# Token-row squares and the first latent-query join moved; plain and rotary key tiles of a head counted apart

**Profile.** How to read it: one execution, slowest core, us unless ns; L and a number is a source line. 1 busy time by engine, 2 the same in 40 slices (tenths; PEclk the granted TensorE clock), 3 DMA queues, 4 the chain that set the end, 5 groups by cost and what they waited for, 6 DMA issues and landing times.

```text
span 627.1 us, 9005 instructions; the slowest of 8 cores (617.6 to 627.1 us)
## 1 busy us (share of the span) xinstructions
PE 588.4 (94%) x3402; PEld 453.2 (72%) x3402; DVE 334.2 (53%) x652; ACT 318.1 (51%) x617; POOL 151.7 (24%) x175
## 2 busy tenths in 40 slices
PE   6999899959999998999999999998999999999996
PEld 4788898949899876888888888998983333443631
DVE  3666664738787846554645746555540052654211
ACT  4566975756877745654655645555550112333100
POOL 0580310001000182460650832234331021110000
PEclk9999899969999999999999999999999999999999
DMA  8997879937776521101302126699999999999996
GB/s 218 308 293 227 238 198 267 287 113 199 216 200 204 168 77 59 67 1 68 99 3 78 56 59 177 173 284 327 311 303 325 332 311 313 333 334 315 332 329 206
DMA packets 38091, 131.85 MB, mean 210 GB/s; under 512 B 4256, under 2 KB 4768, under 8 KB 38048
## 3 DMA queue, kind: packets, MB, share of 16 engines
q1 hardware_dynamic: 36176, 124.88, 64.3%
q10 hardware_dynamic: 1872, 6.40, 3.7%
HBM read 130.74 MB, written 0.52 MB: 209 GB/s over the span
## 4 chain that ended last, share of the span: by engine, by line
PE 69%; DMA 13%; ACT 7%; DVE 6%; issue 2%; POOL 1%; SPq 0%; ACTq 0%; DVEq 0%
PE bank L1741 14%; PE bank L2112 10%; PE bank L1762 7%; PE bank L1764 7%; PE bank L1763 7%; PE bank L1745 6%; PE bank L2097 4%; DMA sq_raw<-in_xs 3%; DMA raw_c<-in_wob 3%; DMA raw_a<-in_wo 3%; DMA raw_a<-in_qup 2%; PE bank L2101 2%; DMA xk_raw<-in_xk 2%; PE bank L2009 2%; PE bank L1968 1%
## 5 line engine op out<-in xcount | busy, mean ns | idle before, releaser
L1162 DVE TENSOR_TENSOR low_a<-raw_a,high_a 128x1024 fp32r<-128x1024 f32 (+2 forms) x111 | 129.8, 1185 | 85.1 <-ACT high_a L736 83.1
L736 ACT ACTIVATE high_a<-raw_a 128x1024 fp32r<-128x1024 f32 (+2 forms) x117 | 114.4, 996 | 54.8 <-DMA raw_a<-in_wo 24.6
L1741 PE MATMUL bank<-xq,high_a 128*128 128x384 f32 x320 | 97.2, 370 | 3.3 <-DVE cq_raw L1197 2.4
L1745 PE MATMUL bank<-xq,low_a 128*128 128x192 f32 x320 | 78.6, 256 | 0.0
L1741 PE MATMUL bank<-qn,high_a 128*128 128x384 f32 x256 | 74.2, 361 | 3.1 <-POOL low_a L647 3.1
L1741 PEld LDWEIGHTS bank<-xq,high_a 128*128 128x128 f32 x320 | 61.6, 194 | 5.7 <-DVE cq_raw L1197 2.5
L1745 PE MATMUL bank<-qn,low_a 128*128 128x192 f32 x256 | 62.1, 252 | 1.0 <-DVE qn L1162 1.0
L1745 PEld LDWEIGHTS bank<-xq,low_a 128*128 128x128 f32 x320 | 62.6, 196 | 0.0
L1762 PE MATMUL bank<-high_a,c_hi 128*128 128x512 f32 x128 | 51.0, 398 | 1.1 <-DVE kr_l L1162 1.0
L1764 PE MATMUL bank<-high_a,c_lo 128*128 128x512 f32 x128 | 50.0, 391 | 0.0
L1741 PEld LDWEIGHTS bank<-qn,high_a 128*128 128x128 f32 x256 | 47.4, 188 | 3.6 <-issue 3.6
(11 more groups left out here) (298 smaller groups left out, 1162.9 us busy)
## 6 DMA issues: line engine op xcount, KB each, us to landing
raw_a<-in_gate SPq DMA_DIRECT2D x32, 512.0 KB, 4.9
raw_a<-in_wo SPq DMA_DIRECT2D x32, 512.0 KB, 6.7
raw_c<-in_bin SPq DMA_DIRECT2D x31, 512.0 KB, 9.0
raw_b<-in_bin SPq DMA_DIRECT2D x30, 512.0 KB, 9.3
raw_c<-in_wob SPq DMA_DIRECT2D x22, 512.0 KB, 15.1
raw_a<-in_qup SPq DMA_DIRECT2D x12, 512.0 KB, 5.2
raw_b<-in_kvw SPq DMA_DIRECT2D x10, 512.0 KB, 8.2
raw_b<-in_wob SPq DMA_DIRECT2D x10, 512.0 KB, 18.0
```

The source lines that it names most:

```text
L736: return nc.scalar.activation(dst, src, ACT.Copy)
L1162: return nc.vector.tensor_tensor(dst, src, high.bitcast(F32), ALU.subtract)
L1741: return nc.tensor.matmul(dst[:, 0:2 * WIN].rearrange("p (a w) -> p a w", a=2), w_hi[:, cols], both, start=first, stop=last)
L1745: return nc.tensor.matmul(dst[:, 0:WIN], w_lo[:, cols], highs, start=False, stop=False)
```

**Old kernel.**

- time, median of 3: 627.32 us (625.64 to 630.1)
- the profiled execution: time, span of its slowest core: 628.95 us, 627.1 us
- spans of the 8 cores: 617.6 to 627.1 us
- granted TensorE clock, mean: 0.986 to 0.992
- busy: TensorE, VectorE, ScalarE, GpSimd: 94%, 53%, 51%, 24%
- chain that ended last: TensorE, DMA, ScalarE, VectorE: 69%, 13%, 7%, 6%
- DMA: moved, mean rate: 131.85 MB, 210 GB/s

**Task.**

```python
def mla_mixer(h, cos, sin, w_in, g_qa, w_q_up, g_kva, w_kv_up, g_qn, g_kn, w_o):   # h = rms_norm(x, a_norm)
    c_q, c_kv, k_rope, gate = split(h @ w_in, [512, 1024, 1088])
    q = (rms_norm(c_q, g_qa) @ w_q_up).reshape(B, S, 16, 192)
    k_nope, v = split((rms_norm(c_kv, g_kva) @ w_kv_up).reshape(B, S, 16, 256), [128])
    k = concatenate([k_nope, k_rope for every head])            # 128 plain, 64 rotary
    q, k = rms_norm(q, g_qn), rms_norm(k, g_kn)
    q, k = (v[..., :128] with apply_rope(v[..., 128:]) for v in (q, k))
    o = dense_causal_attention(q, k, v)
    return (o * silu(gate)) @ w_o                               # then x = x + ...
# after it: shared_kv (rms_norm @ kv_w, key norm, rope), swa_mixer (q, gate = h @ w_in; 32 heads; @ w_o)
```

**Change tried.** The squares of the third and fourth token-row tiles move from after the latents into the first `cq` step, the later ones from gates 2, 4 and 5 to gates 3, 6 and 9, and the key means from gate 6 to gate 10. On ScalarE and VectorE the first latent-query chunk is copied out and joined before the rotary key's halves and join, and before the splits of that step. The first tanh waits for all squares. The three plain weight loads that are made once follow `wo` units 8, 9 and 10 in place of 14, 20 and 26. The semaphores `s_ktr`, `s_kh` and `s_kd` count a head's plain tile and its rotary tile one by one, and every wait on them is doubled or placed accordingly: the next plain transposes wait for `k_lo` alone, and scores begin at `k_lo` and wait for `kr_l` ahead of the rotary products.

```diff
--- before.py
+++ after.py
@@ -92,11 +92,10 @@
 PIECE = XK_UNITS + XQ_UNITS + SQ_RING
 SQUARES = [("xw", i) for i in range(4)] + [("xs", i) for i in range(2 * TT)]
 SQUARED_AT_KEY = {14: 2}
-SQUARED_AT_CQ = {}
-SQUARED_AT_GATE = {0: 6, 2: 8, 4: 10, 5: 12}
+SQUARED_AT_GATE = {0: 6, 3: 8, 6: 10, 9: 12}
 XK_AFTER = {0: 0, 1: 1, 2: 2, 4: 3, 5: 4, 6: 5, 8: 6, 10: 7, 12: 8}
 EARLY_AFTER = (12, 15, 18, 21, 24, 27)
-ONCE_AFTER = (14, 20, 26)
+ONCE_AFTER = (8, 9, 10)
 ONCE_AT, ONCE = 50, len(ONCE_AFTER)
 XQ_AFTER = {9: (0,), 10: (1,), 11: (2,), 13: (3,)}
 XQ_SPLIT = {10: 0, 11: 1, 12: 2, 14: 3}
@@ -673,7 +672,7 @@
                 nc.gpsimd.tensor_tensor(k_tok[:, :, at:at + NOPE], k_tok[:, :, at:at + NOPE], by,
                                         ALU.mult).then_inc(s_ksc, 1)
                 if h >= 2:
-                    pool.wait_ge(s_ktr, h - 1)
+                    pool.wait_ge(s_ktr, 2 * (h - 1))
                 if part < 2:
                     pool.wait_ge(s_rkr, 2 * g + part + 1)
                 nc.gpsimd.tensor_tensor(kr_s[:, h % 2, :, :], kr_tok[:, :, :], by_r, ALU.mult).then_inc(s_krs, 1)
@@ -846,8 +845,6 @@
             splits(unit("cq", KL))
             latents_high(2)
             latents_high(3)
-            rotary_halves()
-            input_squares(4)
 
             def table_sines():
                 for n, v in enumerate((sines, cosines)):
@@ -864,6 +861,8 @@
                 act.wait_ge(s_gm, b + 1)
                 if b:
                     act.wait_ge(s_gate, 1)
+                else:
+                    act.wait_ge(s_xsq, len(SQUARES))
                 nc.scalar.activation(th[:, :, :], gate[:, 8 * b:8 * b + 8, :], ACT.Tanh, scale=0.5).then_inc(s_th, 1)
 
             def head_pair_rotated(p):
@@ -892,13 +891,16 @@
                 square(cq_sq[:, j, :], cq_raw[:, j, :]).then_inc(s_cqsq, 1)
 
             for j in range(KL):
-                splits(end_cq(j))
+                if j:
+                    splits(end_cq(j))
                 second_half(N_CQ + j)
                 if j:
                     latent_queries_high(j - 1)
                 else:
+                    rotary_halves()
+                    splits(end_cq(j))
+                    input_squares(4)
                     rotary_squares()
-                input_squares(SQUARED_AT_CQ.get(j, 0))
                 if j == 1:
                     table_sines()
                 if j == 3:
@@ -938,10 +940,11 @@
                         splits(end_keys(g, t))
 
             def keys_high(h):
-                act.wait_ge(s_ktr, h + 1)
+                act.wait_ge(s_ktr, 2 * h + 1)
                 if h >= 2:
                     act.wait_ge(s_sc, 2 * h - 2)
-                copy(k_hi[:, h % 2, :], bank[1][:, :])
+                copy(k_hi[:, h % 2, :], bank[1][:, :]).then_inc(s_kh, 1)
+                act.wait_ge(s_ktr, 2 * h + 2)
                 copy(kr_h[:, h % 2, :], bank[0][:, :]).then_inc(s_kh, 1)
 
             def values(g):
@@ -1278,7 +1281,6 @@
 
             for j in range(KL):
                 latents_low(j)
-            rotary_joined()
 
             def rotary_keys():
 
@@ -1338,12 +1340,16 @@
                                                op1=ALU.mult).then_inc(s_gate, 1)
 
             for j in range(KL):
-                splits(end_cq(j))
+                if j:
+                    splits(end_cq(j))
                 if j == 3:
                     spread(F_X, P, 2)
                 join(N_CQ + j, cq_raw[:, j, :]).then_inc(s_pd, 1)
                 if j:
                     latent_queries_low(j - 1)
+                else:
+                    rotary_joined()
+                    splits(end_cq(j))
                 if j == 1:
                     latent_mean()
                     input_mean()
@@ -1357,7 +1363,7 @@
                 if j == 1:
                     dve.wait_ge(s_spread, 1)
                     nc.vector.tensor_copy(r_q[:, :], bank[2][:, 0:WIN]).then_inc(s_rq, 1)
-                if j == 6:
+                if j == 10:
                     key_means()
                 if j == 8:
                     gate_scaled(0)
@@ -1400,8 +1406,9 @@
                                                op0=ALU.mult, op1=ALU.add).then_inc(s_kmean, 1)
 
             def keys_low(h):
-                dve.wait_ge(s_kh, h + 1)
-                rest(k_lo[:, h % 2, :], bank[1][:, :], k_hi[:, h % 2, :])
+                dve.wait_ge(s_kh, 2 * h + 1)
+                rest(k_lo[:, h % 2, :], bank[1][:, :], k_hi[:, h % 2, :]).then_inc(s_kd, 1)
+                dve.wait_ge(s_kh, 2 * h + 2)
                 rest(kr_l[:, h % 2, :], bank[0][:, :], kr_h[:, h % 2, :]).then_inc(s_kd, 1)
 
             def values(g):
@@ -1922,7 +1929,7 @@
                     if t == 1 and g == 0:
                         query_sums(Q_CHUNKS // S_GRP - 1)
                     elif t == 1:
-                        pe.wait_ge(s_kd, A_GRP * g)
+                        pe.wait_ge(s_kd, 2 * A_GRP * g)
                     elif t == 0 and g:
                         pe.wait_ge(s_va, 2 * g)
                     elif t == 2 and g == 0:
@@ -1947,7 +1954,7 @@
                     elif t < 2:
                         pe.wait_ge(s_kc, TT * g + TT - (1 - t))
                         if t == 1:
-                            pe.wait_ge(s_kd, A_GRP * g + 3)
+                            pe.wait_ge(s_kd, 2 * (A_GRP * g + 3))
                     else:
                         pe.wait_ge(s_vd if t % 2 else s_va, 2 * g + 1)
 
@@ -1960,19 +1967,22 @@
 
                 pe.wait_ge(s_ksc, h + 1)
                 if h:
-                    pe.wait_ge(s_kd, h)
+                    pe.wait_ge(s_kd, 2 * h - 1)
                 if h % A_GRP == 3:
                     pe.wait_ge(s_vd, 2 * (h // A_GRP) + 2)
                 at = h % A_GRP * NOPE
                 for t in range(TT):
-                    nc.tensor.transpose(bank[1][:, t * P:(t + 1) * P], k_tok[:, t, at:at + NOPE], ident)
+                    mm = nc.tensor.transpose(bank[1][:, t * P:(t + 1) * P], k_tok[:, t, at:at + NOPE], ident)
+                mm.then_inc(s_ktr, 1)
                 pe.wait_ge(s_krs, h + 1)
+                if h:
+                    pe.wait_ge(s_kd, 2 * h)
                 for t in range(TT):
                     mm = nc.tensor.transpose(bank[0][:, t * P:(t + 1) * P], kr_s[:, h % 2, t, :], ident)
                 mm.then_inc(s_ktr, 1)
 
             def scores(h):
-                pe.wait_ge(s_kd, h + 1)
+                pe.wait_ge(s_kd, 2 * h + 1)
                 for t in range(2):
                     if h:
                         pe.wait_ge(s_max, 2 * h + t - 1)
@@ -1980,6 +1990,8 @@
                     dst = bank[2 + t][:, 0:n]
                     a, b = slice(t * OWN, t * OWN + P), slice(WIN + t * OWN, WIN + t * OWN + P)
                     three(dst, qn[:, h, a], qn[:, h, b], k_hi[:, h % 2, 0:n], k_lo[:, h % 2, 0:n], True, False)
+                    if t == 0:
+                        pe.wait_ge(s_kd, 2 * h + 2)
                     nc.tensor.matmul(dst, qr[:, h, a], kr_h[:, h % 2, 0:n], start=False, stop=False)
                     nc.tensor.matmul(dst, qr[:, h, a], kr_l[:, h % 2, 0:n], start=False, stop=True).then_inc(s_sc, 1)
```

**Outcome.** New time over old: 0.9872, so faster.

The changed kernel took 620.24 us (618.89 to 621.22, 4 runs) beside 628.71 us for the kernel before on the same chip (625.64 to 631.4): ratio 0.9872, 95% interval 0.9831 to 0.9914. It is faster, by 8.0 us from the ratio (628.71 x 0.0128), where 13.8 us had been forecast (627.32 - 613.5); 620.24 us lies just outside the range (608 to 620).

The account below looks back on a forecast made before the run. TensorE was taken to bound the first two thirds of the kernel, with DMA near full from the output projection on. Terms 9.5 + 2 + 3 + 0.5 = 15 us, about 14 kept, gave 613.5 us, range 608 to 620.

Parts of the forecast that it names:

- the squares' places: Gate stage: squares at gates 3, 6 and 9 remove 7.8 us of waiting and 1.7 us of low clock, together 9.5 us.
- The first latent-query chunk: Latent-query stage: earlier join gains 2 us of 4.1, part of the wait returning at the second weight tile's split.
- the wait should go: Gate stage: TensorE's 7.8 us wait for q_g vanishes, as gates 3, 6 and 9 have three gate chunks each.
- Attention: Attention stage: key tiles counted apart release plain transposes and scores sooner, gaining 3 us of 5.2 us of kr_l waits.
- The three early plain loads: Three plain loads move bytes into a stretch where DMA isn't yet full, gaining 0.5 us at most.
- should move forward whole: Tail of the kernel: later loads hang on buffers TensorE frees, so the tail moves earlier as a whole.
- The dangerous case: Gate 9: last squares stall ScalarE 7.8 us again, loads delay output-projection weights, attention gains are absorbed; about 631 us.

**Why the prediction was wrong in size.**

The direction was right, and the places were read right; one term of the sum, the squares' places, was mis-sized by a factor of about seven. Below, a core's mean span is the mean over the 8 cores and over a kernel's executions; the errors given are those of the differences.

**Main cause of the outcome.** The kernel became 7.0 us faster by a core's mean span (8.0 us by the ratio of the times, 0.9872), and most of it comes from two parts. The key tiles counted apart, alone, took the kernel to 624.81 us (ratio 0.9958) and a core's mean span down 3.1 us (error 0.4). The first latent-query chunk, joined early, alone brought 2.1 us (error 0.6; 624.95 us, ratio 0.9953). Which of the two is worth more isn't settled by these numbers. The new places of the squares, from which most had been expected, brought 1.3 us alone (error 0.4), while the kernel's own time showed no gain (626.86 us, ratio 0.9997, 0.9968 to 1.0026); with the old places put back in the changed kernel it lost 0.9 us (error 0.9). The three alone make 6.5 us, the whole change 7.0.

**The failed step: with the squares at gates 3, 6 and 9 "the wait should go", 7.8 us of it and 1.7 us of low clock, 9.5 us together.** The wait named did go, but another came in its place. In the gate stage TensorE waited for ScalarE's q_g (a query chunk scaled by its gain) for 6.5 us before and 0.7 us after, and for ScalarE's q_sq (a query chunk squared) for 0.4 us before and 4.3 us after (means of the 8 cores; the 7.8 us was the slowest core's). All its idle time from the first gate join to the last fell only from 8.6 to 6.2 us, and the time lost to the lower clock from 4.5 to 2.8 us, 1.7 us, which is the size forecast for the clock.

What the forecast left out is that the squares are still run. Each pair takes 2.2 us of ScalarE, and 3.1 us with the issue of the next two loads, ahead of the weight split and of the copies that release TensorE. At the old gates this time lay in part under the row loads and in part inside the stall; at gates 3, 6 and 9 it stands by itself. The steps between gate joins (VectorE adds up the two halves of a gate chunk; medians of the 8 cores) show it: gate 3 to 4 grew from 6.1 to 9.0 us, gate 6 to 7 from 7.9 to 10.9, gate 9 to 10 from 5.7 to 7.9, gate 10 to 11 from 8.8 to 9.6, together 8.7 us given back. With 12.5 us gained over gates 1 to 3 and 4 to 6 the stage is 3.8 us shorter. Up to gate 6 the gain is 9.9 us, near the forecast's 9.5, but that is partly luck of the pair of traces, as shown below.

That the cause is ScalarE's own time is shown by two runs. With the last two row loads cut to 16 KB each the step from gate 6 to 7 stayed at 10.9 us, so it isn't DMA traffic. With the last pair moved to gate 8 the step from gate 8 to 9 grew from 7.4 to 9.1 us and the next shrank from 7.9 to 6.0: the cost goes where the squares go. A kernel without these squares at all was not run, so the whole price of the squares is not measured.

At gate 9 the squares stand straight ahead of the first tanh and its table load. The chain of work on core 4 of the changed kernel (start, length, what; us):

```profile
156.49 0.33 ACT tmp L735
156.82 2.08 ACT sq_raw L777 x4
...
158.97 0.14 ACT L866
159.11 1.15 issue
160.26 0.81 ACT th L866
161.08 0.58 issue
161.66 0.56 ACT high_a L735
162.22 0.39 issue
162.60 0.75 ACT high_a L735
...
165.37 0.26 ACT q_sq L740
165.63 0.04 issue
165.67 0.53 PE bank L1863 x8
```

ScalarE runs squares, table load, tanh, and the splits and copies behind them without a pause, 8.8 us from 156.8 to 165.6, and TensorE's product with q_sq starts 40 ns after, 2.4 us late on each of the eight cores. The Trainium skill's page "PSUM — Partial Sum Buffer", section "Engine vs sequencer instructions", calls ScalarE's queue "strict FIFO"; by that, work placed ahead of a split delays it, and the trace agrees. The table load itself is 1.28 us in the trace, from 158.97 to 160.26 where the tanh starts. The Trainium skill's page "ScalarE: Activation LUTs", section "What ACT_TABLE_LOAD costs", gives 1.28 us for it as well, and 1.38 us of drain besides; the 0.07 us from the end of the squares' last piece (158.90) to the load leave no room for the drain here, so this part was measured otherwise in this kernel.

**From 3.8 to 1.3 us.** The pair of traces puts the stage at 3.8 us, the runs put the squares' places at 1.3 us. The trace of the kernel with that part alone shows 4.0 us too at the last gate, but it was the fastest of ten executions: its cores' mean span is 619.3 us where that kernel's mean is 620.6, and that of the profiled execution of before is 622.5 where the mean is 621.9. This accounts for 1.9 us (620.6 - 619.3 + 622.5 - 621.9). The other traces say the same. From the join of gate 0 to the last gate's the four profiled kernels with the squares at the old gates took 113.5, 112.0, 111.2 and 111.5 us, the five with them at gates 3, 6 and 9 took 109.7, 109.7, 109.7, 110.1 and 111.1 us: means 112.1 and 110.1, so 2.0 us. The kernel before is the longest of its four. Up to gate 6 the means differ by 8.3 us, and 6.3 us of it are given back. What is left between 2.0 and 1.3 us is within twice the error.

**The first latent-query chunk, 2 us counted of a 2.4 us wait and 1.7 us of low clock: right.** 2.1 us alone, 1.6 us (error 0.9) lost when undone. The mechanism was as told: the wait for the first join is gone, the clock stays full from 68 to 80 us, and a wait of 1.2 us for a weight split comes back (cores 4 and 7). The row loads of the gate stage also start some 4 us sooner, but that does not shorten the stall behind them: with this part alone TensorE still waits 3.9 to 8.1 us for q_g on the eight cores (mean 6.3, where it was 6.5).

**Attention, 3 us counted of 5.2 us of waits for kr_l, VectorE's low part of the rotary key tile: right.** 3.1 us with the counts alone. The waits for kr_l vanish on all eight cores and 2.1 us of waits for kr_s, GpSimd's rotary key tile, appear, which leaves 3.1 of 5.2.

**The three early plain loads, 0.5 us at most: not contradicted.** With them put back in the changed kernel a core's mean span is 0.5 us longer with an error of 1.0, so it isn't shown that they bring anything.

**The stages behind attention "should move forward whole": right.** From TensorE's first product with the second layer's weights to the last add it is 153.1 us before and 153.4 after, though DMA is nearly full there.

The dangerous case named in the prediction, the last squares at gate 9 ahead of the first tanh stalling ScalarE for 7.8 us again, came in another form: the stall behind the loads did not return, but ScalarE's own work held TensorE up for 2.4 us there.

**What to carry to other kernels.**

A stall behind a load in an in-order queue has two prices: the wait for the data, and the time of the work that needs it. Moving the work later removes the first alone; the second is partly hidden as long as there is a wait and stands by itself once it is gone, so subtract it before adding up the gain. Two tiles under one semaphore count make the first tile's consumers wait for the second tile's work; counting them apart was the surest gain here (3.1 us, error 0.4), and could be read directly from the waits. A wait is better priced by its mean over the cores than by the slowest core's: 6.5 us here, not 7.8. And where parts are worth 1 to 3 us of 620, one profiled execution of each kernel can be off by 2 us: compare mean spans of the cores over many executions.

**What the runs showed of the hardware.**

The granted clock makes a short hole dearer than it looks. In the kernel before, TensorE was busy for 9.44 of the 12 us from 68 to 80 us (mean of the 8 cores), and the clock was granted at 0.86 on each of them, part of the stretch at the lower of its two levels, 1.2 GHz in place of 2.4. With the first latent-query chunk joined early and nothing else changed the gap was shorter, 10.64 us busy, and the clock full on all eight cores. So 1.2 us less idle time went with 1.7 us less lost to the clock (0.14 x 12); the second was larger than the first. The drop does not follow from the hole alone: over the four profiled kernels with the old order, 25 of 32 cores had 0.86 in this stretch, five had 0.72 and two 1.00, at the same busy time (9.57, 9.58 and 9.57 us on one core of each), while all 48 cores with the new order had 1.00. And with 3.2 us of idle time on average in the 55 us from 205 us on, in the kernel before, the clock stayed at 1.00.

DMA latency was not what it seemed either. On core 4 of the changed kernel a 512 KB weight load that left beside two row loads took 7.97 us to land and stood in the chain that ended last; yet with those row loads cut from 512 to 16 KB each, the step from gate 6 to gate 7 that it seemed to set stayed at 10.9 us, with ScalarE's squares, splits and copies on the chain in its place.
